# Feed-forward weight panels stored in DRAM as two halves of 1024 columns

### Which function is being tuned?

```python
def reference(x, ..., w_gate, w_up, w_down, g_ffn_post):   # D_MODEL 2048, D_FF 5632, SEQ 512, f32
    h = rms_norm(x, g_mix_pre)
    proj = h @ w_in
    ...                                     # two groups of attention heads, 2048 columns together
    x = x + rms_norm(jnp.concatenate([out_a, out_b], -1) @ w_o, g_mix_post)
    h = rms_norm(x, g_ffn_pre)
    ff = (jax.nn.silu(h @ w_gate) * (h @ w_up)) @ w_down
    return x + rms_norm(ff, g_ffn_post)
```

### What does the change do?

The panels of gate, up and down leave `w_stream` for a tensor of their own, `w_halves`, in which columns 0 to 1023 of all 128 partitions come first (512 KB), and then columns 1024 to 2047. The DMA of such a panel writes the same bytes to the same places, in pieces of 4 KB, and reads the two pieces of one partition from addresses 512 KB apart. The order of the loads, the slots, the waits and TensorE's work stay. The other panels, those of the projections and of w_o, keep rows of 8 KB.

```diff
                 if n == N_ALL - 1:
                     for half in range(2):
                         columns = slice(1024 * half, 1024 * half + 1024)
-                        sync.dma_start(raw[PLACE[n]][:, columns], w_stream[stream_no(n), :, columns]
+                        sync.dma_start(raw[PLACE[n]][:, columns], w_halves[n - N_GU, half]
                                        ).then_inc((w_in[PLACE[n]], tail_in)[half], 16)
                 elif is_first(n):
                     sync.dma_start(raw[PLACE[n]][:, 0:W1_COLS], w_first[n - n // 5]).then_inc(w_in[PLACE[n]], 16)
+                elif n >= N_GU:
+                    sync.dma_start(raw[PLACE[n]][:, :].rearrange("p (h c) -> p h c", h=2),
+                                   w_halves[n - N_GU].rearrange("h p c -> p h c")).then_inc(w_in[PLACE[n]], 16)
                 else:
                     sync.dma_start(raw[PLACE[n]][:, :], w_stream[stream_no(n)]).then_inc(w_in[PLACE[n]], 16)
...
-        wo[0:WO_EARLY], panels(ukv[:, :, NOPE:].reshape(LORA, -1), LORA), wo[WO_EARLY:],
-        np.concatenate([gate, up], axis=1).reshape(-1, P, 2048), panels(a["w_down"][0], DFF)])
+        wo[0:WO_EARLY], panels(ukv[:, :, NOPE:].reshape(LORA, -1), LORA), wo[WO_EARLY:]])
+    w_halves = np.concatenate([np.concatenate([gate, up], axis=1).reshape(-1, P, 2048), panels(a["w_down"][0], DFF)])
+    w_halves = w_halves.reshape(-1, P, 2, 1024).transpose(0, 2, 1, 3)
```

More of the change, by code:

```diff
@@ L201, in visible, with build @@
     return np.tile(m, (2, 1))
-def build(nc, x_t, positions, small_in, matrices_in, mask_in, buckets, rel_bias, w_first, w_stream, out):
+def build(nc, x_t, positions, small_in, matrices_in, mask_in, buckets, rel_bias, w_first, w_stream, w_halves, out):
     ctx = ExitStack()
@@ L1463 @@
               "rel_bias": np.ascontiguousarray(a["rel_bias"]), "w_first": w_first,
-              "w_stream": np.ascontiguousarray(w_stream)}
+              "w_stream": np.ascontiguousarray(w_stream), "w_halves": np.ascontiguousarray(w_halves)}
     maps = []
@@ L1475 @@
     build(nc, d["x_t"], d["positions"], d["small"], d["matrices"], d["mask"], d["buckets"], d["rel_bias"],
-          d["w_first"], d["w_stream"], out)
+          d["w_first"], d["w_stream"], d["w_halves"], out)
     r = run_bass_kernel_spmd(nc, maps, core_ids=list(range(CORES)))
```

### What does the profiler show before the change?

One profiled execution on the slowest core, in us unless ns is written; L12 is line 12 of the kernel. 1 busy time (PEld: TensorE's weight loads), 2 busy tenths in 40 slices (PEclk: granted clock), 3 DMA queues, 4 the chain that ended last, 5 costly groups with the idle time before them and its releaser, 6 DMA issues.

```text
span 608.5 us, 5483 instructions; the slowest of 8 cores (602.8 to 608.5 us)
## 1 busy us (share of the span) xinstructions
PE 507.8 (83%) x2280; PEld 232.3 (38%) x2280; DVE 111.0 (18%) x215; ACT 103.7 (17%) x209; POOL 64.5 (11%) x78
## 2 busy tenths in 40 slices
PE   4999999479999979999999999767677658676773
PEld 3777764264434445333433333222122112121221
DVE  5599634015320041000000000000000000000003
ACT  6537341044212211010000000000000001000000
POOL 3467600031000020000000000000000000000001
PEclk9999999859999998888888888899999999999997
DMA  8999999994298999999999999999999999999991
GB/s 252 328 248 328 336 339 327 334 337 154 79 304 308 311 345 338 348 345 340 331 339 345 348 339 336 337 337 344 345 341 339 338 332 347 346 344 338 345 298 40
DMA packets 33157, 190.32 MB, mean 313 GB/s; under 512 B 5627, under 2 KB 6956, under 8 KB 11820
## 3 DMA queue, kind: packets, MB, share of 16 engines
q1 hardware_dynamic: 29468, 187.15, 91.2%
q10 hardware_dynamic: 3664, 2.81, 2.1%
HBM read 189.41 MB, written 1.59 MB: 314 GB/s over the span
## 4 chain that ended last, share of the span: by engine, by line
DMA 49%; PE 44%; DVE 4%; ACT 1%; POOL 0%; SPq 0%; issue 0%; ACTq 0%; DVEq 0%; POOLq 0%
PE bank L376 43%; DMA raw<-w_stream 39%; DMA mask<-mask 6%; DMA x_raw<-x_t 5%; DVE ang L805 1%; DVE low L813 0%; DVE x_lo L805 0%; PE bank L1241 0%; DVE yg L1081 0%; PE bank L1288 0%; ACT junk L578 0%; POOL sp L470 0%; ACTq L584 0%; ACT sq L528 0%; DVE n_y L818 0%
## 5 line engine op out<-in xcount | busy, mean ns | idle before, releaser
L376 PE MATMUL bank<-raw,x_g 128*64 128x512 f32 x704 | 185.1, 679 | 28.2 <-DMA raw<-w_stream 23.9
L376 PE MATMUL bank<-raw,hid 128*64 128x512 f32 x352 | 86.5, 614 | 41.5 <-DMA raw<-w_stream 41.5
L376 PEld LDWEIGHTS bank<-raw,x_g 128*64 128x64 f32 x704 | 53.4, 152 | 148.6 <-issue 110.4
L376 PEld LDWEIGHTS bank<-raw,hid 128*64 128x64 f32 x352 | 22.7, 138 | 99.9 <-DMA raw<-w_stream 51.4
L1050 DVE TENSOR_TENSOR gu<-bank,r_ffn 128x512 f32<-128x512 f32 x11 | 7.6, 692 | 220.8 <-PE bank L376 220.8
L376 PE MATMUL bank<-high,x_hi 128*128 128x512 f32 (+1 forms) x80 | 31.3, 392 | 9.9 <-DVE low L813 9.9
L495 POOL TENSOR_TENSOR hid<-gu,act_h 128x256 f32<-128x256 f32 x11 | 8.0, 726 | 234.2 <-ACT act_h L752 234.2
L376 PE MATMUL bank<-low,x_hi 128*128 128x512 f32 (+1 forms) x80 | 30.8, 385 | 0.0
L376 PE MATMUL bank<-high,x_lo 128*128 128x512 f32 (+1 forms) x80 | 30.6, 382 | 0.0
L376 PE MATMUL bank<-raw,mix 128*64 128x512 f32 x128 | 29.7, 600 | 0.5 <-ACT mix L528 0.5
L528 ACT ACTIVATE g_rows<-bank 128x512 f32<-128x512 f32 x11 | 6.6, 597 | 112.0 <-PE bank L376 112.0
(11 more groups left out here) (208 smaller groups left out, 460.3 us busy)
## 6 DMA issues: line engine op xcount, KB each, us to landing
raw<-w_stream SPq DMA_DIRECT2D x166, 1024.0 KB, 32.7
raw<-w_first SPq DMA_DIRECT2D x16, 416.0 KB, 13.9
x_raw<-x_t SPq DMA_DIRECT2D x16, 256.0 KB, 12.3
band_all<-band_row ACTq DMA_DIRECT2D x1, 1024.0 KB, 12.4
raw<-w_stream SPq DMA_DIRECT2D x2, 512.0 KB, 28.8
sp<-band_all ACTq DMA_DIRECT2D x2, 384.0 KB, 24.9
x_own<-x_t ACTq DMA_DIRECT2D x1, 512.0 KB, 8.9
matrices<-matrices SPq DMA_DIRECT2D x1, 320.0 KB, 13.1
```

The lines of the kernel that those rows point to most:

```text
L376: return nc.tensor.matmul(out_, lhs, rhs, start=first, stop=last)
```

### What were the times without the change?

| what | before |
|---|---|
| time, two runs | 609.55 and 630.45 us, median 620.0 us |
| time of the profiled execution | 610.28 us |
| its span, slowest core (all cores) | 608.5 us (602.8 to 608.5) |
| TensorE matmuls busy | 507.8 us (83%) |
| moved by DMA | 190.32 MB, mean 313 GB/s |
| chain that ended last | DMA 49%, TensorE 44% |

### What happened to the run time?

New time over old: 1.0134, so slower.

The changed kernel takes 1.34% longer: ratio to the kernel before 1.0134, 95% interval 1.0115 to 1.0152, which is 8.2 us of 610. That lies within 2%, but clear of zero. The median is 616.6 us (615.76 to 632.72). Ratios here leave out the runs in which some cores had a lowered TensorE clock and ran longer; the median of before, 620.9 us, still holds them, and beside the first four experiments they are six of the kernel before's seven. Those experiments are therefore compared by three things: the DMA rates, the least times, and the "die span". A die is half of the chip, cores 0 to 3 or 4 to 7; the die span takes the smaller of the two dies' median spans in each run, and of these the median over the runs.

A forecast was written before the change was run, and what follows sets the result against it. The prediction took the feed-forward stage to be bound by the DMA transfer of its weights. To the 610 us before it added 2 us for the further rows, giving 612 us, with 602 to 624 us to hold 8 times in 10.

The forecast's parts named there:

- What bounds the stage: Feed-forward stage: transfer of its weights bounds it, 138.4 MB at 339 GB/s taking 408 us; each per cent about 4 us.
- The cost of a row: Feed-forward panels: one more row cost per 387 ns, at most 8 to 10 us in all; 2 us counted.
- The 8 to 10 ns themselves: Stretch 18 to 24 us, short rows at 312 GB/s: 139 ns a row against 127 to 130 by bytes alone.
- The queue: SyncE's queue: about ten panels in flight, 32.7 us to land, so twice the rows should not starve the engines.
- The way to the other side: Weight reads: two regions at once spread the eight cores' reads better, lifting the rate by 3%, ending at 598 us.
- Within 2%: Whole kernel: time within 2% of before, chance 0.65; faster by over 2% 0.15, slower by over 2% 0.20.

The follow-up runs named there:

- the first four experiments: On one chip: changed kernel again, 4 KB rows with near pieces, 2 KB rows, one DMA per half; die spans 614.1, 615.7, 634.2, 614.0 us, kernel before 605.7.

### Why the prediction came out too low

The main cause: cutting each 8 KB row of the feed-forward weights in two adds 8 rows for each of the 16 DMA engines in each of 131 panels, 1,048 for each engine, and every row costs its engine some 8 to 9 ns besides its bytes, while the engines bound the stage. By the time lost that is 8.2 us / 1,048 = 7.8 ns. The traces' records of single packets (one row is one packet) show the cost by itself: from 350 to 570 us the median packet took 309 ns for a row of 8 KB, 159 ns for 4 KB and 84 ns for 2 KB, which is 9 ns and 37.5 ns for each KB in all three.

Three runs leave the count of rows as the cause. With 4 KB rows read from one unbroken panel in DRAM, as in the kernel before, the kernel still took 1.0146 times as long (1.0089 to 1.0203). With rows of 2 KB, 3,160 more for each engine, its least time was 24.8 us above the least of the kernel before, 7.8 ns a row; that rests on one run of the kernel before (613.41 us, its six others took 620.87 us and more), and the median spans of the less disturbed half of the chip lay 28.5 us apart, 9.0 ns a row. And with rows of 8 KB and at most five panels in flight it took 0.9993 times as long (0.9973 to 1.0013).

- **What bounds the stage: right.** The prediction had the weights' transfer as the bound, each per cent of rate being worth about 4 us. The rate fell from 339.5 to 334.4 GB/s in 350 to 570 us and from 341.0 to 332.3 in 240 to 350 us, 1.5 and 2.6%, and the last panel landed 7.1 us later in the profiled runs (600.74 against 593.67 us), with the same 14.8 us behind it.
- **The cost of a row: the step that failed.** The prediction worked out 8 to 10 ns a row, or 8 to 10 us in all, from a stretch at the start with rows of 2 and 3.25 KB at 312 GB/s. Then it set most of that aside ("probably the small transfers of the start and not a cost of the row") and counted 2 us. The runs gave 7.8 ns and 8.2 us. Its reason was that other early stretches ran nearer to the late rate. On that core the stretches of 12 to 18 and 24 to 30 us did, at 350 and 348 GB/s, but by the packet records half of their bytes came in rows of 8 KB. And the mix alone does not set such a rate: on the other seven cores 12 to 18 us ran at 238 to 361 GB/s, with 40 to 54% of the bytes in rows of 8 KB. Only this term was mis-sized: 610 + 8.2 gives 618 us, in the range of 602 to 624, where the forecast said 612.
- **The 8 to 10 ns themselves were in part luck.** The prediction's own figures, 139 ns against 127 to 130, differ by 9 to 12 ns. They are of one core, and over the eight cores the same 18 to 24 us ran at 291 to 339 GB/s. The trace of the kernel before had a firmer row price: its packets of 2 KB took 84 ns in the median and those of 8 KB 309 ns, so four of the first cost 27 ns more than one of the second, for three further rows.
- **The queue: right.** The prediction held that about ten panels in flight left room for twice the rows. The change brought the time to land down to 22.8 us, some seven panels, which looks like a loss of depth. Five panels in flight of 8 KB rows kept 340.4 GB/s, so a depth of seven is not what costs.
- **The way to the other side: did not happen.** Reading in two regions at once was to lift the rate by 3%. With the pieces 4.5 KB apart in place of 512 KB the rate was 332.1 GB/s, beside 331.9 for the change on the same chip, so distance does nothing here either way.
- **Within 2%: right,** with 0.65 on it; but a forecast of "2 us" would not have told anyone that the change does harm, and the trace had the means to say so.

The Trainium skill, "DMA: Bandwidth & Descriptors", section "Why small descriptors are slow (HBM only)", names two mechanisms: a fixed overhead of some 3 cycles for each packet on a bus inside the DMA engine, and 32 bytes of metadata for each DMA operation over the fabric. An estimate from it, with the 850 MHz that the same page has for the fabric, is 3.5 ns and 32 B / 21 GB/s = 1.5 ns, 5 ns together or 5.2 us for this kernel. The runs show a fixed cost of this kind, but a larger one, 7.8 ns by the time lost and 9 ns by the packets. The same page, "Latency and other measured facts", reports 207 GB/s for copies between DRAM tensors whose rows lie 512 KiB apart, where a padded pitch of 4 MiB gave 214. Here only the two pieces of a partition lie that far apart, and no loss from it is seen: pieces 512 KB apart and 4.5 KB apart both gave 332 GB/s.

What stays open: in which step of a packet's handling the 9 ns are spent. A row of 4 KB is shorter both where it is read and where it is written in every run here. Nor was it found what sets the number of panels in flight once the rows are shorter.

### What carries over to other kernels?

Where a stage is bound by the weight stream, multiply the rows that each DMA engine gains by some 8 to 9 ns, and take that for the loss, even if the rows stay as long as 4 KB and the DMA as large as 1 MB. Look at the count of packets on the page and not only at MB and DMA share: the share stood at 1.00 while the rate went from 340 to 317 GB/s. Of the three layouts of 4 KB rows in DRAM tried here none was faster than another; what costs is that each row is cut.

### What did the hardware show beyond that?

- Five megabytes in flight kept the 16 DMA engines at their full rate with all eight cores reading (340.4 GB/s at 15.7 us to land, against 339.5 at 32.7 us in the kernel before). The other slots of the 20 store panels ahead for TensorE; they added nothing to the rate.
- The loss for each row isn't constant over the run. From 240 to 350 us the change cost (3.156 - 3.075) us / 8 = 10 ns a row, from 350 to 570 us (3.136 - 3.089) / 8 = 6 ns; on one chip, 4 KB rows from unbroken panels against 8 KB rows gave 12 and 7 ns. The median packet was the same in both stretches, 309 and 159 ns, so the 9 ns are constant and the time that packets are held up differs. Why was not found.
- With rows of 4 KB a panel lands after 22.8 us and with rows of 2 KB after 17.5 us, in place of 32.7 us, though each panel moves more slowly: some 7.3 and 5.3 panels are in flight in place of 10.6. The queues take in fewer bytes when rows are shorter.
